# Latent attention by pairs of heads with its preparation between the query units, and the convolution spread over two weight groups

**Profiler page.** How to read it: one execution, slowest core, us unless ns; L and a number is a source line. 1 busy time by engine, 2 the same in 40 slices (tenths; PEclk the granted TensorE clock), 3 DMA queues, 4 the chain that set the end, 5 groups by cost and what they waited for, 6 DMA issues and landing times.

```text
span 1992.7 us, 34663 instructions
## 1 busy us (share of the span) xinstructions
PE 1854.7 (93%) x13499; PEld 1703.3 (85%) x13499; DVE 1176.0 (59%) x1910; ACT 868.0 (44%) x1450; POOL 186.9 (9%) x121
## 2 busy tenths in 40 slices
PE   5999998899999999999968999999999998899996
PEld 4889854799999979999957699999889854799995
DVE  5776555566556546665567566555776555566553
ACT  2555411345544475554432455544555411345542
POOL 2000023110011002001130020011000023110011
PEclk9999999899999999999978899999999999899998
DMA  3455422455555515555422045555455422455541
GB/s 126 140 140 178 134 80 101 138 160 168 169 162 172 185 42 157 169 164 167 147 56 88 1 148 169 169 164 154 143 140 176 133 80 101 138 161 167 169 164 61
DMA packets 157118, 273.01 MB, mean 137 GB/s; under 512 B 22357, under 2 KB 29506, under 8 KB 157002
## 3 DMA queue, kind: packets, MB, share of 16 engines
q1 hardware_dynamic: 157002, 271.38, 43.7%
HBM read 250.57 MB, written 20.78 MB: 136 GB/s over the span
## 4 chain that ended last, share of the span: by engine, by line
PE 80%; DVE 13%; ACT 4%; issue 2%; POOL 1%; SPq 1%; DMA 0%; POOLq 0%; ACTq 0%; DVEq 0%
PE PS L1502 78%; DVE CV__88 L968 2%; PE PS L1507 2%; DVE WLO L903 2%; ACT CV__88 L653 1%; DVE QT L1164 1%; ACT WHI L599 1%; SPq L331 1%; DVE QT L1169 0%; DVE TMPX L997 0%; DVE C L1126 0%; DVE HL L958 0%; DVE BST L1103 0%; ACT HH L656 0%; DVE XGL L921 0%
## 5 line engine op out<-in xcount | busy, mean ns | idle before, releaser
L903 DVE TENSOR_TENSOR WLO<-RAWT,WHI 128x512 fp32r<-128x512 f32 (+1 forms) x904 | 647.5, 731 | 533.5 <-ACT WHI L599 531.8
L599 ACT ACTIVATE WHI<-RAWT 128x512 fp32r<-128x512 f32 (+1 forms) x904 | 554.4, 626 | 712.8 <-PE PS L1502 712.4
L1502 PE MATMUL PS<-XGH,WHI 128*128 128x288 f32 x1776 | 531.1, 299 | 30.6 <-DVE WLO L903 30.1
L1502 PE MATMUL PS<-HH,WHI 128*128 128x288 f32 (+1 forms) x1792 | 529.9, 296 | 11.8 <-DVE HL L1191 10.5
L1502 PE MATMUL PS<-HH,WLO 128*128 128x288 f32 (+1 forms) x1792 | 530.5, 296 | 0.0
L1502 PE MATMUL PS<-HL,WHI 128*128 128x288 f32 (+1 forms) x1792 | 529.5, 295 | 0.0
L1502 PE MATMUL PS<-XGH,WLO 128*128 128x288 f32 x1776 | 526.1, 296 | 0.0
L1502 PE MATMUL PS<-XGL,WHI 128*128 128x288 f32 x1776 | 525.3, 296 | 0.0
L1502 PEld LDWEIGHTS PS<-XGH,WHI 128*128 128x128 f32 x1776 | 334.8, 189 | 42.5 <-DVE WLO L903 36.4
L1502 PEld LDWEIGHTS PS<-HH,WHI 128*128 128x128 f32 x1792 | 338.0, 189 | 15.3 <-ACT NST L740 13.4
L1502 PEld LDWEIGHTS PS<-HL,WHI 128*128 128x128 f32 x1792 | 338.1, 189 | 0.0
(11 more groups left out here) (315 smaller groups left out, 1573.1 us busy)
## 6 DMA issues: line engine op xcount, KB each, us to landing
RAWT<-in_w_ff_dram SPq DMA_DIRECT2D x256, 512.0 KB, 3.6
RAWT<-in_a_w_up_dram SPq DMA_DIRECT2D x64, 512.0 KB, 3.7
RAWT<-in_a_w_down_dram SPq DMA_DIRECT2D x32, 512.0 KB, 3.7
RAWT<-in_b_w_qkv_dram SPq DMA_DIRECT2D x24, 512.0 KB, 3.7
RAWT<-in_a_w_q_dram SPq DMA_DIRECT2D x16, 512.0 KB, 3.8
RAWT<-in_a_w_k_dram SPq DMA_DIRECT2D x16, 512.0 KB, 3.6
RAWT<-in_a_w_v_dram SPq DMA_DIRECT2D x16, 512.0 KB, 3.6
C<-in_state_mlstm_C_dram SPq DMA_DIRECT2D x8, 1024.0 KB, 5.6
```

The costliest lines, as they stand in the source:

```text
L599: act.activation(hi, raw, ACT.Copy).then_inc(weight_hi, 1)
L903: dve.tensor_tensor(lo, raw, hi, ALU.subtract).then_inc(weight_lo, 1)
L1502: return pe.matmul(out, lhsT, rhs, start=start, stop=stop, **kw)
```

**Timings so far.**

| | us |
|---|---|
| median of three runs | 1993.39 (1989.25 to 1993.44) |
| profiled execution | 1994.49 |
| its span | 1992.7 |
| TensorE busy | 1854.7 (93%) |
| VectorE busy | 1176.0 (59%) |
| ScalarE busy | 868.0 (44%) |
| GpSimd busy | 186.9 (9%) |
| mean granted TensorE clock | 0.968 |

**Reference program.**

```python
def _mla_mixer(h, ckv_past, kr_past, q_off, w_dq, g_q, w_uq, w_dkv, g_kv, w_ukv, w_o):
    cq = _rmsnorm(h @ w_dq, g_q)                                  # 1024 -> 384
    q = (cq @ w_uq).reshape(bsz, t_len, 16, 64 + 32)
    q_nope, q_rope = q[..., :64], _rope(q[..., 64:], q_off)
    kv_a = h @ w_dkv                                              # 1024 -> 256 + 32
    ckv, kr = _rmsnorm(kv_a[..., :256], g_kv), _rope(kv_a[..., 256:], q_off)
    # sample: 128 past rows of ckv and kr stand before the new ones
    kv = jnp.einsum('bsc,chd->bshd', ckv_all, w_ukv)              # 64 key + 64 value columns a head
    # scores = (q_nope k_nope + q_rope kr) * 96 ** -0.5, visible where key // 64 <= query // 64
    o = softmax(scores) @ v
    return o.reshape(bsz, t_len, 1024) @ w_o, (ckv, kr)

def _mlstm_mixer(...):
    up = h @ w_up                                                 # 1024 -> 2 x 2048
    xm, z = up[..., :2048], up[..., 2048:]
    xc = conv_b
    for j in range(4):
        xc = xc + xpad[:, j:j + t_len] * conv_w[j]
    xc = jax.nn.silu(xc)
    # then q, k from xc and v from xm, and the recurrence
```

**Patch.** The query heads are computed in 12 units of 384 columns (four heads a group), and their plain and rotated parts go to separate tiles. The preparation is no step of its own: past rows are transposed inside dkv, the key's rotation, the sums of squares and the norm stand between the query units, and the transposed outputs between the blocks of ukv. The queries are no longer scaled by their norm; it goes into the scale of the exponential, by query row (CVQ). The heads run by pairs: head a of a pair takes rows 64a to 64a+63 for the plain scores and 32 of those rows for the rotated ones, and columns 64a to 64a+63 for the values. The mask is one more product over the two diagonal blocks (IDENR by MSKR). The first pair's scores stand before the last value block, the sample's scores come with the odd pairs, the last pair's values inside co, and co's units 2 and 3 are split during the heads. In the mLSTM layers, tap 3 and the low parts of xm and xc move from the group behind the convolved half to the next group.

```diff
             add(("dkv", i), 4, 2, 1)
-            add(("uq", i), 8, 3, 8)
-            add(("ukv", i), 4, 2, 8)
+            add(("uq", i), 12, 1, 4, False)
+            add(("ukv", i), 4, 2, 4)
             add(("co", i), 8, 2, 2)
...
                         ins = act.activation(CV_[:, a, 0:291], TMPX[:, a, 0:291], ACT.Identity,
                                              bias=COLS[:, b0:b0 + 1], scale=COLS[:, w0:w0 + 1])
                     ins.then_inc(conv_first, 1)
-                    act.activation(HH[:, 16 + 4 * x:20 + 4 * x, 0:TP], TMPX[:, :, 3:3 + TP], ACT.Copy)
-                    act.activation(HH[:, 16 + 4 * x:20 + 4 * x, TP:T], TMPX[:, :, 262:294], ACT.Copy) \
-                       .then_inc(xm_hi, 1)
                 def more(g, n):
-                    if g % 2 and n == 1:
+                    if g % 2 == 0 and n == 6:
+                        f = slice(16 + 2 * g, 20 + 2 * g)
+                        act.activation(HH[:, f, 0:TP], TMPX[:, :, 3:3 + TP], ACT.Copy)
+                        act.activation(HH[:, f, TP:T], TMPX[:, :, 262:294], ACT.Copy).then_inc(xm_hi, 1)
+                    if g % 2 and n == 5:
                         xc_half(la, g // 2)
                 stream(act, st, split, last[0], last[1], after, None, more=more)
...
                     act.activation(SIGZ[:, 4 * x:4 * x + 4, :], SIGZ[:, 4 * x:4 * x + 4, :], ACT.Sigmoid) \
                        .then_inc(sigz_out, 1)
-                stream(act, ST["qkv", i], split, lambda: xc_half(la, 3), None,
-                       lambda x, b: gate(x - 1) if 1 <= x < 5 else None)
+                stream(act, ST["qkv", i], split, None, None,
+                       lambda x, b: gate(x - 1) if 1 <= x < 5 else None,
+                       more=lambda x, n: xc_half(la, 3) if x == 0 and n == 1 else None)
             def mlstm_mix(i, la):
...
                 def more(g, n):
                     x = g // 2
-                    if g % 2 == 0 and n in (4, 5, 6):
-                        conv_tap(la, x, n - 3)
-                    if g % 2 == 0 and n == 7:
+                    if g % 2 == 0 and n in (4, 6):
+                        conv_tap(la, x, n // 2 - 1)
+                    if g % 2 and n == 3:
+                        conv_tap(la, x, 3)
+                    if g % 2 and n == 5:
                         xm_half(la, x)
-                    if g % 2 and n == 4:
+                    if g % 2 and n == 7:
                         xc_half(la, x)
                 stream(dve, st, split, last[0], last[1], after, more=more, at0=3)
-                last[:] = [lambda: after(7, 1), lambda: xc_half(la, 3)]
+                def finish():
+                    conv_tap(la, 3, 3)
+                    xm_half(la, 3)
+                last[:] = [lambda: after(7, 1), finish, lambda: xc_half(la, 3)]
             def mlstm_qkv(i, la):
                 st = ST["qkv", i]
...
                         ins = dve.tensor_copy((QT if m == 0 else VT_)[:, 4 * h:4 * h + 4, :], bank)
                     ins.then_inc(group_out, 1)
-                stream(dve, st, split, last[0], last[1], after)
+                def more(x, n):
+                    if x == 0 and n == 2:
+                        last[2]()
+                stream(dve, st, split, last[0], last[1], after, more=more)
                 return lambda: after(11, 1)
             def mlstm_mix(i, la, evac_last):
...
+                for c in range(12):
+                    split(uq, None, c)
+                    if c == 2:
+                        dve.wait_ge(unit_done, ST["dkv", i].u1)
+                        dve.tensor_tensor(CKR_[:], PS[0:32, 6, 0:T], RSTD[0:32, :], ALU.mult)
+                        dve.tensor_tensor(CKF[:], PS[:, 4:6, 0:T], over4(RSTD[:], 2), ALU.mult).then_inc(group_out, 1)
+                    if c == 4:
+                        dve.wait_ge(krot_done, 1)
+                        dve.tensor_scalar(CVQ[:, 0, 0:3], PS[:, 7, 288:291], 1.0 / CQR, EPS, ALU.mult, ALU.add)
+                        dve.tensor_tensor(KRT[:], PS[:, 7, 0:T], sin, ALU.mult)
+                        link(dve.tensor_tensor(KR[:, 0:T], PS[:, 3, 0:T], cos, ALU.mult))
+                        dve.tensor_tensor(KR[:, 0:T], KR[:, 0:T], KRT[:], ALU.add).then_inc(kro_out, 1)
+                    if c == 6:
+                        dve.wait_ge(cstat_done, 1)
+                        dve.tensor_scalar(CVK[:, 0, :], PS[:, 3, 0:T], 1.0 / CKR, EPS, ALU.mult, ALU.add) \
+                           .then_inc(cv_out, 1)
+                    if c == 8:
+                        dve.wait_ge(cy_out, 1)
+                        newton(CRST[:], CVK[:, 0, :], CVK[:, 1, :], CVK[:, 2, :])
+                        for b in range(2):
+                            ins = dve.scalar_tensor_tensor(CKV[:, b, 0:T], CKF[:, b, :], COLS[:, GKV + b:GKV + b + 1],
+                                                           CRST[:], ALU.mult, ALU.mult)
+                        ins.then_inc(ckv_out, 1)
+                    if c == 10:
+                        dve.wait_ge(ck_hi, 1)
+                        dve.tensor_tensor(CKL[:], CKV[:], CKH[:].bitcast(F32), ALU.subtract).then_inc(ck_lo, 1)
+                dve.wait_ge(cy_out, 2)
+                newton(CVQ[:, 3, 0:3], CVQ[:, 0, 0:3], CVQ[:, 1, 0:3], CVQ[:, 2, 0:3])
+                dve.tensor_scalar(CVQ[:, 4, 0:3], CVQ[:, 3, 0:3], CSCALE, None, ALU.mult)
+                dve.tensor_scalar(CVQ[:, 5, 0:3], CVQ[:, 3, 0:3], -CSCALE, None, ALU.mult).then_inc(cs_out_q, 1)
+                for u in range(3):
+                    split(ukv, None, u)
+                rotate(0)
+                split(ukv, None, 3)
+                rotate(1)
+                values(0)
+                split(ukv, None, 4)
+                split(ukv, None, 5)
+                values(1)
+                split(ukv, None, 6)
+                split(ukv, None, 7)
+                values(2)
+                return lambda: values(3)
...
+                def top(p):
+                    z, c = PS[:, 2 * ((p + 1) % 2):2 * ((p + 1) % 2) + 2, :], CST_[:, p % 2]
+                    dve.wait_ge(cs_sc, p + 1)
+                    dve.reduce_max(c[:, 0, :, 0], z[:, :, 0:128], AX_X)
+                    link(dve.reduce_max(c[:, 0, :, 1], z[:, :, 128:384], AX_X))
+                    dve.tensor_tensor(c[:, 1], c[:, 0], CVQ[:, 5, 0:2].unsqueeze(1).to_broadcast([P, 2, 2]),
+                                      ALU.mult).then_inc(c_max, 1)
+                def normed(p):
+                    c = CST_[:, p % 2]
+                    dve.wait_ge(c_exp, p + 1)
+                    link(dve.reciprocal(c[:, 3], c[:, 2]))
+                    for x, k0, n in ((0, 0, 128), (1, 128, 256)):
+                        pb = PB[:, p % 3, :, k0:k0 + n]
+                        ins = dve.tensor_tensor(pb, pb, c[:, 3, :, x:x + 1].to_broadcast([P, 2, n]), ALU.mult)
+                    ins.then_inc(c_nrm, 1)
+                top(0)
+                last_values()
+                normed(0)
+                for s in range(1, CH // 2 + 3):
+                    g = s // 2
+                    sample = s < CH // 2 and s % 2
+                    if s < CH // 2:
+                        top(s)
+                    if sample:
                         dve.wait_ge(ss_sc, g + 1)
                         if g:
                             dve.wait_ge(ss_xp, g)
                         link(dve.reduce_max(CSTS[:, 0:1], PS[:, 6, 0:160], AX_X))
...
+                        dve.tensor_tensor(CSTS[:, 1:2], CSTS[:, 0:1], CVQ[:, 5, 2:3], ALU.mult).then_inc(ss_max, 1)
+                    if 2 <= s < CH // 2 + 1:
+                        normed(s - 1)
+                    p = s - 2
+                    if 0 <= p < CH // 2:
+                        dve.wait_ge(c_xp, p + 1)
+                        dve.tensor_copy(PTB[:, p % 2, 1, :], PS[:, 7, 0:384]).then_inc(c_pt1, 1)
+                    if sample:
                         dve.wait_ge(ss_exp, g + 1)
                         link(dve.reciprocal(CSTS[:, 3:4], CSTS[:, 2:3]))
                         dve.tensor_scalar(CPS[:], CPS[:], CSTS[:, 3:4], None, ALU.mult).then_inc(ss_nrm, 1)
...
+                    p = s - 3
+                    if p >= 0:
+                        dve.wait_ge(c_ohi, p + 1)
+                        dve.tensor_tensor(HL[:, p, :], PS[:, 4, 0:T], HH[:, p, :].bitcast(F32), ALU.subtract) \
+                           .then_inc(c_olo, 1)
+                    if s == 3:
+                        for u in (2, 3):
+                            split(ST["co", i], 0, u)
...
+            def mla_scores(p):
+                b0, g = 2 * ((p + 1) % 2), p // 2
+                if p == 0:
+                    pe.wait_ge(kn_out, 1)
+                    pe.wait_ge(rot_out, 2)
+                    pe.wait_ge(cxp_out, 3)
+                    pe.wait_ge(msk_out, 1)
+                if p == 1:
+                    pe.wait_ge(kn_out, 4)
+                if p >= 2:
+                    pe.wait_ge(c_exp, p - 1)
```

(196 more changed lines are left out.)

453 lines of the change are left out of this document (171 added, 282 removed).

**Forecast.** TensorE was taken to bound the kernel (93% busy), except in the latent attention and two convolution stages. Gains of 17 + 13 + 2 + 13 + 7 = 52 us gave a forecast of 1941 us, range 1927 to 1961.

**After the run.** Faster: a run takes 3.5% less time than it did.

The changed kernel takes 1920.16 us (median of four runs, 1918.78 to 1925.8) against 1991.32 us before: a ratio of 0.9648, 95% interval 0.9626 to 0.967, or 71 us less. That is 7 us under the low end of the range. The profiled execution is the longest of the four; the other three took 1918.78 to 1920.64 us.

What follows compares the result with a forecast made beforehand.

Steps and rivals of the forecast that it cites:

- the convolution's term: Two convolution stages (mLSTM up-projections): spreading the convolution gives back about a third of 23.5 us of TensorE waits, 7 us.
- The attention's sum: Latent attention: preparation 17, query stage 13, keys and values 2 and heads 13 us gained, 45 us together.
- The preparation: Latent attention, preparing the latents: placed between the query units, 17 of its 18.9 us should go.
- The query stage: Latent attention: from 144 to 108 products of 288 columns, 34 us becomes 18, less waiting, so 13 us gained.
- the 2 to 4 us of waiting for the latents' low part: Query stage: waiting expected to remain, subtracted from the fall from 34 to 18 us, leaving 13 us gained.
- Keys and values with the wait behind: Latent attention: takes in first scores and transposes, loses the wait behind; 27.7 becomes 26 us, 2 gained.
- The heads: Latent attention: two heads of a pair side by side, eight pairs with fill 43 instead of 55.7 us, 13 gained.
- the list of waits: Two convolution stages: TensorE waits 14.5 and 9.0 us for VectorE's weight splits, queued behind convolution work.
- The strongest way to slower: Query stage through heads: short engine chains keep the clock at 0.5, 174 against 117.6 us, total about 2025; slower 0.03.

**Why the prediction was near in the attention and too small in the convolution.**

The main cause of the gain is the latent attention: with it alone the kernel took 1943.76 us against 1990.85 us, 47.1 of the 71 us. The prediction had put 45 us on it. By the windows most of it is the preparation, which no longer stands by itself (about 18 us), and the query stage (15.5 us). The step that failed is the size of the convolution's term: "Spreading the convolution should give back about a third of 23.5 us, 7". It gave 24.2 us by the two up-projections (104.9 to 92.8 us each), and put back alone on top of the new attention it gave 23.6 us (1943.76 to 1920.16 us). That one term is why the time, 1920.16 us, lies below the range that began at 1927: with 7 us in place of 23.6 it would have been about 1937 us. The attention's sum came out near what was measured, but in the heads partly by luck.

Step by step:

- **The preparation, 17 us forecast.** TensorE had done 5.47 us of work in 18.90 us there. Now the first query product starts before the last dkv product ends, and dkv is 1.3 us longer: about 18 us won. Right.
- **The query stage, 13 us forecast.** From 34.2 to 18.7 us, 15.5 won, a part of it by the granted clock, which was 0.90 before and 1.00 after. The products were sized rightly (18.32 us busy); the 2 to 4 us of waiting for the latents' low part did not come: there were 0.4 us between the query products and the keys' products.
- **Keys and values with the wait behind, 2 us forecast.** From 27.7 to 26.1 us, with the first pair's scores inside. Right.
- **The heads, 13 us forecast.** From 57.2 us, taken up to the first product of the output projection, to 42.4 us by the first profile of each kernel, so 14.8. The number was met, the reason given for it (two heads side by side) only in part. The prediction set pairs sized by rows at full clock, 43 us, against 55.7 us measured at a granted clock of 0.74, and so booked the clock as a gain of the pairs. The kernel before ran the first 28.7 us of its heads at half clock (1.2 of 2.4 GHz, a granted clock of 0.50), the changed kernel about 10 us. In a second profile of the unchanged kernel, with about 10 us at half clock as well, the heads took 49.0 us, only 6.6 us more than in the changed kernel, and of these the first pair's scores (2.1 us) and the last pair's values (1.1 us) just moved to the neighbouring stages. At full clock four heads took 10.90 us before and 9.36 us after, some 6 us over sixteen heads. That the two heads do run side by side is shown: with the products of a pair issued head by head the kernel took 1941.94 us, 21.8 us more. This is what the new layout depends on, and not what it won over the old one. Here the Trainium skill's page "TensorE: Matmul & The Clock Gate" (Part 3: Packing small matmuls) says that products in different row or column tiles of the array run at the same time; the trace agrees, with 1.71 us for the scores of two heads side by side against 3.40 us one after the other.
- **The output projection.** It is 1.3 us longer, since the last pair's values are now in it; no term of the sum had that.
- **The convolution, 7 us forecast.** Three things were read wrongly. First, the list of waits was taken for the loss. It names 8.8 us of idle time in the up-projection of layer 3, but at 0.132 us a product, the spacing in the stage's first group, the 672 products of the other seven groups need 89 us and took 104.9: 16 us were lost. The rest is the slower start behind each gap and products at half clock (the granted clock was 0.91 from 1390 to 1410 us and 0.98 over the stage, against 1.00 after). Second, the 14.5 us listed for layer 0 hold one wait of 5.5 us ahead of the stage that no convolution causes. Third, the share of a third had no row behind it, while the timeline had the answer: with a tap of 1.8 us behind each of three splits, VectorE delivered a unit each 2.45 us and TensorE used one each 1.59 us, so four slots of lead ran dry behind every convolved half. With two splits between taps, tap 3 and the low part of xm in the next group, and the low part of xc later in it, the loss fell from 16 to 4 us a layer, and what is left are mainly three waits (2.2 us) at the stage's start.

The lead was lost on two engines. With VectorE's order changed alone (and the activation of xc on ScalarE that it needs), the two stages shrank by 7.5 and 6.8 us (1972.57 us in all); with only ScalarE's 1.34 us of copies moved behind later splits, by 4.7 and 4.6 us (1978.10 us). Together that is 23.6 of the 24.2 us.

The Trainium skill's page "Perfetto Trace Analysis" (Identifying the Most-Contended Engine) says that the busy share of matmuls is a bad measure of TensorE's distance from its best, and that of weight loads a good one. The trace agrees: layer 3's up-projection became 12.1 us shorter, its matmuls' idle time fell by 6.8 us only (9.05 to 2.24), that of the weight loads by 10.4 us (13.65 to 3.29).

The strongest way to slower, half clock from the query stage through the heads, did not come about: the granted clock was 1.00 in the query stage and in that of keys and values, and 0.88 in the heads.

**What to carry to other kernels.**

Where one engine feeds another through a few slots, compare the rate of delivery with the rate of use over the stretch between two long instructions, and size the loss by the stage's length against its products at full speed, not by the list of waits. Work that must be done on the feeding engines belongs between splits in pieces that leave the lead intact, and both feeding engines count. Half-height and half-width products pay only if neighbours in the order lie in different parts of the array: the same products in another order cost 22 us here. And a stretch at half clock has to be brought to full clock before its length is set against a sum of full-speed rows, or the clock is counted as a gain of the change: of 14.8 us won in the heads, 8.1 us is the difference between two executions of the unchanged kernel.

**What was not expected of the hardware.**

- A product over 32 rows took as long as one over 64: 0.85 us for the rotated scores of a pair and 0.86 us for the plain ones (1074.94, 1075.80, 1076.65 in the changed kernel). Splitting the 96 rows in two therefore doubled the score work of one head, from 0.76 us for a head's scores with the mask rows before to 1.70 us (head by head). Even side by side, the scores of two heads with their mask take 2.14 us (1.71 and 0.43) against 1.52 us before; the values, 1.12 us for two heads instead of 2.22, pay it back.
- The granted clock in the heads of the kernel before was 0.75 in one execution and 0.90 in another, for 8.1 us, with the same instructions; in both, TensorE had waited 4.8 us for an eviction just ahead. With the changed attention the heads took 42.4 us at 0.88 in the profile of the changed kernel and 39.4 us at 1.00 in that with the convolution of before. What decides between them was not tried.
